# Gate and up weights in 8 KB runs, with the tokens stored in the matching feature order

### What does this kernel compute?

```python
h = layer_norm(DN_ALPHA * h + mix, ln1_g[l], ln1_b[l])
ffn = hier_moe(h, ...)          # w_gate, w_up: (4, 8, 2048, 512); w_down: (4, 8, 512, 2048)
h = layer_norm(DN_ALPHA * h + ffn, ln2_g[l], ln2_b[l])

# hier_moe, with w_full zero for every expert that a token did not choose
for g in range(N_GROUPS):
    h = jax.nn.silu(jnp.einsum("btd,edf->btef", x, w_gate[g])) * jnp.einsum("btd,edf->btef", x, w_up[g])
    y = y + jnp.einsum("btef,efd->btd", h * w_full[:, :, g, :, None], w_down[g])
```

### What does the change do?

The rows of a gate or up piece go to the partitions by `(q p k)` and no more by `(q k p)`: partition p receives four neighbouring rows of 512 floats, one run of 8 KB, where it had four rows of 2 KB that lay 128 rows apart. The block k of a piece then holds the features 4p + k. So that the gather needs no strided reads, the shift add of LayerNorm 1 writes the tokens to a new view, `tokens`, in the order (q, k, m), for both tiles. It reads `rows` and the shift in the order of the features and writes with steps of 128 elements (512 bytes) in the innermost dimension. The copy to `total` reads with those steps and writes in the order of the features. The tokens stand in `scaling`; `y_sb` and `hid_t`, which stood there, move to `rows`.

```diff
-        y_sb = scaling[:, 0:2048].rearrange("p (n c) -> p n c", n=4)
-        hid_t = scaling[:, 2048:2560].rearrange("p (a c s) -> p a c s", a=2, c=2)
+        tokens = scaling[:, :].rearrange("p (t d) -> p t d", t=TT)
+        rows_flat = rows[:, :, :].rearrange("p t d -> p (t d)")
+        y_sb = rows_flat[:, 0:2048].rearrange("p (n c) -> p n c", n=4)
+        hid_t = rows_flat[:, 2048:2560].rearrange("p (a c s) -> p a c s", a=2, c=2)
...
-        w_gate_v = io["exp_w_gate"].rearrange("l g e (q k p) f -> (l g e) q p k f", p=P, k=KP)
-        w_up_v = io["exp_w_up"].rearrange("l g e (q k p) f -> (l g e) q p k f", p=P, k=KP)
+        w_gate_v = io["exp_w_gate"].rearrange("l g e (q p k) f -> (l g e) q p k f", p=P, k=KP)
+        w_up_v = io["exp_w_up"].rearrange("l g e (q p k) f -> (l g e) q p k f", p=P, k=KP)
...
+        def by_piece_row(v):
+
+            return v.rearrange("p (q m k) -> p q m k", q=GU_PIECES, k=KP)
+
+        def by_piece_step(v):
+
+            return v.rearrange("p (q k m) -> p q m k", q=GU_PIECES, k=KP)
...
-            nc.gpsimd.tensor_tensor(rows[:, TT - 1, :], rows[:, TT - 1, :], shift1, ALU.add).then_inc(h2_ready, 1)
+            nc.gpsimd.tensor_tensor(by_piece_step(tokens[:, TT - 1]), by_piece_row(rows[:, TT - 1]), by_piece_row(shift1), ALU.add).then_inc(h2_ready, 1)
             for t in range(TT):
                 pool.wait_ge(h2_ready, TT)
-                ins = nc.gpsimd.tensor_scalar(out=total[:, t, :], in0=rows[:, t, :], scalar1=ALPHA, scalar2=0.0,
+                ins = nc.gpsimd.tensor_scalar(out=by_piece_row(total[:, t]), in0=by_piece_step(tokens[:, t]), scalar1=ALPHA, scalar2=0.0,
                                               op0=ALU.mult, op1=ALU.add)
...
-            V.tensor_tensor(rows[:, 0, :], rows[:, 0, :], shift1, ALU.add).then_inc(h2_ready, 1)
+            V.tensor_tensor(by_piece_step(tokens[:, 0]), by_piece_row(rows[:, 0]), by_piece_row(shift1), ALU.add).then_inc(h2_ready, 1)
...
-                        ins = mm(psum[:, bank, k * P:(k + 1) * P], rows[:, t, kk * P:(kk + 1) * P], pick[:, t, :], t == 0, t == TT - 1)
+                        ins = mm(psum[:, bank, k * P:(k + 1) * P], tokens[:, t, kk * P:(kk + 1) * P], pick[:, t, :], t == 0, t == TT - 1)
```

### What does the profiler show before the change?

The page is one execution under the profiler, slowest core; times in us unless marked ns, Lnnn a source line. Parts: engine busy times, 40 slices in busy tenths (PEclk is TensorE's granted clock), DMA queues, the critical chain, the costliest instruction groups (busy, mean ns, idle before and its releaser), DMA issues.

```text
span 1451.6 us, 17651 instructions
## 1 busy us (share of the span) xinstructions
PE 1317.4 (91%) x7140; PEld 710.2 (49%) x7140; DVE 439.1 (30%) x851; ACT 280.6 (19%) x405; POOL 270.9 (19%) x91
## 2 busy tenths in 40 slices
PE   2899987899499999999999999999999999999994
PEld 1899976899444334344342433424243342434331
DVE  4997897711830111111111111110111111010136
ACT  3334545633201011010110101101010110101011
POOL 5588744588500000000000000000000000000002
PEclk9999998999799999999999999999999999999997
DMA  8365533488479999999999999999999999999992
GB/s 260 93 199 175 174 117 116 145 300 310 174 272 378 406 393 400 400 392 406 387 406 393 400 402 391 406 387 406 395 399 404 389 406 387 406 395 397 404 401 96
DMA packets 210515, 477.75 MB, mean 329 GB/s; under 512 B 7207, under 2 KB 56807, under 8 KB 192423
## 3 DMA queue, kind: packets, MB, share of 16 engines
q1 hardware_dynamic: 208944, 471.89, 87.4%
q0 software_dynamic: 960, 5.03, 1.0%
q10 hardware_dynamic: 567, 0.21, 0.1%
HBM read 475.00 MB, written 2.10 MB: 329 GB/s over the span
## 4 chain that ended last, share of the span: by engine, by line
PE 43%; SPq 38%; DVE 9%; DMA 4%; issue 3%; ACT 2%; POOL 1%; DVEq 0%; ACTq 0%
PE psum L1264 43%; SPq L370 33%; SPq L392 4%; DMA w_raw<-in_w_in 2%; DVE psum L917 2%; DMA ring<-in_exp_w_down 1%; DMA w_raw<-in_w_out 1%; POOL w_lo L505 1%; DVE scratch L912 1%; ACT w_hi L580 1%; DVE act_lo L972 1%; DVE scratch L917 1%; DVE scratch L957 1%; DVE act_lo L868 0%; DVE region L1257 0%
## 5 line engine op out<-in xcount | busy, mean ns | idle before, releaser
L1264 PE MATMUL psum<-ring,turned 128*64 128x512 f32 x2112 | 481.1, 598 | 20.2 <-DMA ring<-in_exp_w_up 17.9
L1264 PEld LDWEIGHTS psum<-ring,turned 128*64 128x64 f32 x2112 | 142.4, 136 | 333.1 <-issue 277.5
L505 POOL TENSOR_TENSOR w_lo<-w_raw,w_hi 128x2048 fp32r<-128x2048 f32 x48 | 223.4, 4661 | 119.1 <-ACT w_hi L580 118.9
L1264 PE MATMUL psum<-ring,scaling 128*64 128x512 f32 x1056 | 237.4, 597 | 8.6 <-DMA ring<-in_exp_w_down 8.1
L1154 DVE TENSOR_TENSOR region<-region,psum 128x512 f32<-128x512 f32 x128 | 88.0, 687 | 497.6 <-PE psum L1264 497.6
L541 POOL TENSOR_TENSOR region<-region,ring 128x1152 f32<-128x1152 f32 x1 | 3.2, 3200 | 1046.7 <-ACT region L807 1046.7
L1264 PEld LDWEIGHTS psum<-turned,rows 128*128 128x128 f32 x1088 | 129.3, 194 | 48.1 <-issue 35.6
L1264 PE MATMUL psum<-scaling,turned 128*128 128x512 f32 x272 | 150.4, 641 | 0.1
L1264 PE MATMUL psum<-turned,rows 128*128 128x128 f32 x1088 | 139.3, 282 | 8.6 <-ACT turned L741 7.3
L1264 PEld LDWEIGHTS psum<-ring,scaling 128*64 128x64 f32 x1056 | 73.5, 137 | 136.8 <-issue 133.5
L580 ACT CAST w_hi<-w_raw 128x2048 fp32r<-128x2048 f32 x48 | 91.3, 1904 | 164.1 <-PE psum L1264 140.2
(11 more groups left out here) (202 smaller groups left out, 744.9 us busy)
## 6 DMA issues: line engine op xcount, KB each, us to landing
ring<-in_exp_w_gate SPq DMA_DIRECT2D x132, 1024.0 KB, 14.2
ring<-in_exp_w_up SPq DMA_DIRECT2D x132, 1024.0 KB, 14.5
ring<-in_exp_w_down SPq DMA_DIRECT2D x132, 1024.0 KB, 17.4
w_raw<-in_w_in SPq DMA_DIRECT2D x16, 2048.0 KB, 9.1
w_raw<-in_w_out SPq DMA_DIRECT2D x8, 2048.0 KB, 8.3
rows<-in_x SPq DMA_DIRECT2D x2, 1024.0 KB, 6.6
scratch<-in_ln_in_g POOLq DMA_DIRECT2D x1, 1024.0 KB, 8.1
scratch<-in_ln_in_b POOLq DMA_DIRECT2D x1, 1024.0 KB, 11.1
```

The costliest lines, as they stand in the source:

```text
L505: nc.gpsimd.tensor_tensor(split_part(w_lo, j), raw_part(j), split_part(w_hi, j), ALU.subtract).then_inc(w_lo_ready, 1)
L1264: return nc.tensor.matmul(dst, lhs, rhs, start=first, stop=last)
```

### What were the times without the change?

| | us |
|---|---|
| median of 3 runs | 1455.04 (1454.85 to 1455.04) |
| profiled execution, own time | 1453.72 |
| its span | 1451.6 |
| PE busy | 1317.4 (91%) |
| PE weight load busy | 710.2 (49%) |
| DVE busy | 439.1 (30%) |
| ACT busy | 280.6 (19%) |
| POOL busy | 270.9 (19%) |
| DMA packets | 210,515 for 477.75 MB, mean 329 GB/s |
| chain that ended last | PE 43%, SyncE's queue 38%, DVE 9%, DMA 4% |

### What was expected?

The prediction took the expert loop to go from transfer-bound in late pairs (63.25 us) to TensorE-bound throughout (60.07 us). Its sum was 1455.0 - 29.8 (loop) + 5 (router delay) = 1430 us, range 1422 to 1442.

### Faster or slower?

Faster: a run takes 1.6% less time than it did.

The kernel with the change takes 1432.45 us (median of four, 1431.3 to 1433.48) against 1455.04 before: a ratio of 0.9841 (95% interval 0.9824 to 0.9858), 22.6 us less. The prediction said 1430 us, within 1422 to 1442, and gave faster 0.93.

What follows compares the result with a forecast made beforehand.

Steps and rivals of the forecast that it cites:

- The size of the loop's gain: Expert loop: at TensorE's 60.07 us a pair, last place transposes start at 1355.5 instead of 1385.28 us, removing 29.8 us.
- Run length as the reason for the two rates: Expert loop loads: 415 to 426 GB/s read as down's 8 KB runs, 385 to 390 as gate and up's 2 KB.
- The delay ahead of the loop: Router stretch before the first gather: permuted GpSimd accesses hold back VectorE's small operations, an estimated 5 us of delay.
- the sum: Whole kernel: 1455.0 - 29.8 + 5 = 1430 us, the loop's gain and the router delay.
- the predicted 5: Router stretch: estimated 5 us of delay from GpSimd's accesses in steps of 512 bytes.
- the predicted growth of its shift add: Router stretch: 512-byte steps may lengthen GpSimd work, including its 6.42 us second shift add, by half or more.
- The strongest case against: Expert loop: low rate not from run length, 63.25 us a pair stays, about 1460 us; same 0.03, slower 0.04.

### Why was the prediction right, and where it was short?

**The main cause.** Gate and up, two thirds of the weight bytes, landed at 384 to 391 GB/s in runs of 2 KB; in 8 KB runs they land at about 423, as the down pieces always did. One pair of experts moves 25.17 MB. TensorE needs 60.07 us for a pair; the transfers took 63.25 us and set the period of the late pairs, and now they take an estimated 59.5 to 59.8 us (at 421 to 423 GB/s) and TensorE waits for none. With the 8 KB runs alone, and the tokens left in their order, the kernel took 1425.8 us, 29.6 less than the 1455.4 of the kernel before; with the new token order alone it took 1462.1 us, 6.7 more. The sum, -22.9 us, is the change's -22.6.

**The size of the loop's gain: right.** The prediction let every pair follow the one before in TensorE's own period, set the start of the last pair by that, and expected 29.8 us. The stretch from the first full pair to the last pair's place transposes went from 930.69 to 900.98 us, 29.7 less. It was not the busy time that told this (TensorE was busy 91% before), but the change of period within the loop: 60.07 us for the early pairs, while the filled ring lasted, and 63.25 for the late ones.

**Run length as the reason for the two rates: right.** With gate and up in 4 KB runs, all else as in the changed kernel, they landed at 408 to 411 GB/s. A packet (one run) on one of 16 engines takes 2048 B / (387/16 GB/s) = 84.7 ns and 8192 B / (422/16) = 310.6 ns; the line through these gives 9.4 ns for each packet beside 0.0368 ns a byte, and 410 GB/s for 4 KB. The slope is 27.2 GB/s an engine, 435 GB/s for 16; it rests on two rates, and with 388 and 423, or 387 and 420, in their place it gives 436 or 432. The Trainium skill ("DMA: Bandwidth & Descriptors", Where 436 GB/s comes from) states a ceiling of 435.2 GB/s for the 16 ports; within that spread the slope agrees with it. The same page of the Trainium skill (Why small descriptors are slow) states an overhead of about 3 cycles for each packet, which at the 850 MHz of the section on the ceiling would be an estimated 3.5 ns; the runs show 9.4 ns, and the measurement decides.

**The delay ahead of the loop: the mechanism right, its size short.** The prediction put 5 us on GpSimd's permuted accesses, which hold back VectorE's router operations. From the last operations ahead of the changed ones (VectorE scales the turned tiles for the router) to the mask of chosen experts that TensorE waits for, the trace shows 4.9 us more. But 2.2 us more stood behind it, which the sum did not have: TensorE idled 20.25 us in place of 15.35, and the first 16 expert matmuls ran for the most part at a granted clock of 0.50, 5.89 us in place of 3.65. In all the stretch cost 7.3 us, and 1455.0 - 29.7 + 7.3 = 1432.6 meets the measured 1432.45. The missed term is the clock behind a longer wait. After the idle time the clock was at 0.50 in both kernels; it came back an estimated 7.1 us after TensorE's first new matmul before, in time for the expert matmuls, and 12.7 us after it with the change. In the three traces with 20.2 us of idle time these 16 matmuls took 5.72 to 6.11 us, in the three with 13.7 to 15.4 us they took 3.65. That the longer idle time is what delayed the return is argued from these six traces; it was not varied by itself.

**That the 4.9 us met the predicted 5 is in part luck.** The prediction took both GpSimd's shift add and its copies to be half as long again or more, and VectorE's shift add to be almost free. The copies are the larger part, 3.6 us: two copies of 128x2048 with a read step of 512 bytes took 7.37 us against 3.76 with contiguous reads. Holding them until VectorE had written the first one-hot matrices, by which TensorE gathers, brought the kernel to 1424.1 us, 8.3 less than the changed kernel, with everything else in place. That is more than the copies had added, as the run takes their whole hold away, and the clock's 2.2 us with it. The other 1.3 us are VectorE's own write. VectorE's add and GpSimd's operations exclude each other, it seems: counted from the end of GpSimd's gain multiply (380.30 us before, 382.60 after), VectorE's add needed 2.14 us before and 3.53 after; counted from the end of that add, GpSimd's shift add needed 4.36 and 4.27 us. So the permuted write costs VectorE 1.4 us and GpSimd nothing; the predicted growth of its shift add did not come, and the copies doubled. These are differences of row ends, not a run of their own.

The Trainium skill ("SBUF — State Buffer", SBUF: two separate sides) says the port pair that VectorE and GpSimd share is locked for a whole instruction and the other engine blocks fully. The trace agrees: two operations of 128x8 elements took 3.99 and 3.37 us in the changed kernel and ended with GpSimd's running operation; with the copies held back the second took 0.17 us.

**The strongest case against** was that gate and up land slowly for another reason than run length; the rate would stay low, the router delay would remain, and the time would be 1460 us. The kernel with the new token order and 2 KB runs shows what that would have cost: 1462.1 us. It did not come about, as run length was the reason.

### What carries over to other kernels?

When one stream carries transfers of two run lengths, the rate in short windows gives each its own price, and a second look at the period of early and late iterations tells how much a full ring hides; once TensorE waits for no transfer, longer runs bring nothing more (4 KB runs gave 1432.8 us, 8 KB 1432.45). The transfers may even be a little slower than the compute, by an estimated 0.8 us a pair with 4 KB runs, as long as the full ring covers the sum of the lags. The permutation that makes weight runs long has to be paid on the other operand: place its strided side where no critical VectorE work runs, as a GpSimd operation of a few microseconds holds VectorE's smallest ones until it ends. A longer wait just ahead of dense TensorE work may cost more than its own length: here the wait grew by 4.9 us to 20.25 us, and the first 16 expert matmuls took another 2.2 us, most of them at half of the full clock; behind a wait of 15.35 us they ran at full speed.

### What did the hardware show beyond expectation?

- GpSimd's copy of 128x2048 float32 took 1.88 us with contiguous reads and 3.69 us with reads in steps of 512 bytes; its add of the same size, which writes in such steps, took no longer (4.36 and 4.27 us by the ends of rows). The permuted side has 4 elements in its innermost dimension, and the step and this shortness were not varied apart.
- A two-input add of VectorE with permuted writes took an extra 1.4 us for 2048 elements a partition.
- The 9.4 ns of each packet leave 2 KB runs 8% below 8 KB runs (387 against 422 GB/s).
- After 20.25 us of idle TensorE the clock was still at 0.50 when the expert matmuls began, 8.16 us after its first new matmul. After 15.35 us of idle it was at 0.50 too when TensorE began, but at 1.00 when the expert matmuls followed, 8.05 us later.
